# Latent attention: the order in which a head's four query blocks are taken

### What is the reference?

```python
def causal_attention(q, k, v):
    ...
    def one_block(args):
        q_blk, blk = args
        s = jnp.einsum('bhqd,bhkd->bhqk', q_blk, kt,
                       preferred_element_type=jnp.float32) * scale
        qpos = blk * Q_BLOCK + jnp.arange(Q_BLOCK)
        s = jnp.where(kpos[None, :] <= qpos[:, None], s, -jnp.inf)
        p = jax.nn.softmax(s, axis=-1).astype(vt.dtype)
        return jnp.einsum('bhqk,bhkv->bhqv', p, vt)

    out = lax.map(one_block, (qb, jnp.arange(nb)))
```

### What was edited?

The units of a head are taken in the order fourth, first, third, second block instead of first to fourth. The order of the engines' loops, the buffers and the waits stay as they are, but for the wait on `pv_done` in `turn_out`, which stays with the first unit of a head.

```diff
@@ -373,6 +373,10 @@
             c = 32 + 16 * (h // 4) + 4 * b + h % 4
             return qstat[:, c:c + 1]
 
+        def unit2(u):
+
+            return u // NB, (3, 0, 2, 1)[u % NB]
+
         def head_at(u):
 
             return u // NB if 0 <= u < MH * NB and u % NB == NB - 1 else None
@@ -910,16 +914,16 @@
 
 
             def soft(u):
-                h, b = divmod(u, NB)
+                h, b = unit2(u)
                 act.wait_ge(bias_ready, 32 + u + 1)
                 p = prob2[:, u % 4, 0:(b + 1) * P]
                 act.activation(p, p, ACT.Exp, bias=stat[:, 16 + u % 4:17 + u % 4], scale=q_scale(h, b),
                                accum_out=stat[:, 20 + u % 4:21 + u % 4]).then_inc(exp_done, 1)
 
             def turn_out(u):
-                h, b = divmod(u, NB)
+                h, b = unit2(u)
                 act.wait_ge(p_turned, 32 + u + 1)
-                if b == 0 and h >= 2:
+                if u % NB == 0 and h >= 2:
                     act.wait_ge(pv_done, NB + h - 1)
                 act.activation(pT2[h % 2][:, 0:b + 1, b * P:(b + 1) * P],
                                pb[2 + u % 2][:, 0:(b + 1) * P].rearrange("p (k q) -> p k q", q=P), ACT.Copy).then_inc(pt_act, 1)
@@ -2110,7 +2114,7 @@
                     lo(M_OUT + 1)
                 if 1 <= u <= MH * NB:
                     invert_sum(32 + u - 1)
-                    scale_probs(32 + u - 1, prob2[:, (u - 1) % 4, 0:((u - 1) % NB + 1) * P])
+                    scale_probs(32 + u - 1, prob2[:, (u - 1) % 4, 0:(unit2(u - 1)[1] + 1) * P])
                 if head_at(u - LAG - 3) is not None:
                     h = head_at(u - LAG - 3)
                     dve.wait_ge(att_hi, NB + h + 1)
```

### Where does the old version spend its time?

The page is one execution under the profiler, slowest core; times in us unless marked ns, Lnnn a source line. Parts: engine busy times, 40 slices in busy tenths (PEclk is TensorE's granted clock), DMA queues, the critical chain, the costliest instruction groups (busy, mean ns, idle before and its releaser), DMA issues.

```text
span 2621.0 us, 29179 instructions
## 1 busy us (share of the span) xinstructions
PE 2519.8 (96%) x10874; PEld 1783.7 (68%) x10874; DVE 1153.9 (44%) x1747; ACT 745.2 (28%) x1036; POOL 30.5 (1%) x26
## 2 busy tenths in 40 slices
PE   7989879999998799999999999999999999999999
PEld 2777533333333588888888888888887566888887
DVE  5776432222224544435544433444436455544432
ACT  3126311001002333323333323333223435433321
POOL 0000000000001100000000000000000000000000
PEclk9999989999999899999899999999999999999999
DMA  6650549999995132322233322333322120322332
GB/s 245 202 190 13 209 176 421 422 422 422 422 422 233 64 97 96 106 99 84 65 96 96 114 99 75 96 96 96 111 89 84 54 72 10 95 96 96 105 101 74
DMA packets 81001, 403.97 MB, mean 154 GB/s; under 512 B 9000, under 2 KB 9384, under 8 KB 56112
## 3 DMA queue, kind: packets, MB, share of 16 engines
q1 hardware_dynamic: 80944, 403.22, 42.2%
HBM read 401.08 MB, written 2.10 MB: 154 GB/s over the span
## 4 chain that ended last, share of the span: by engine, by line
PE 88%; DVE 5%; DMA 3%; ACT 2%; issue 1%; POOL 0%; SPq 0%; DVEq 0%; ACTq 0%; POOLq 0%
PE pair L949 21%; PE pair L951 21%; PE pair L950 21%; PE pair L1167 9%; PE pair L1193 4%; PE pair L1133 2%; PE pair L1154 2%; DMA stage<-in_w_in 2%; ACT wH L565 1%; PE pair L1478 1%; PE pair L1348 1%; DMA adaw<-in_w_ada 1%; PE pair L1071 1%; DVE acc L1562 1%; PE pair L1462 1%
## 5 line engine op out<-in xcount | busy, mean ns | idle before, releaser
L1502 DVE TENSOR_TENSOR wL<-stage,wH 128x1024 fp32r<-128x1024 f32 (+2 forms) x303 | 393.6, 1300 | 833.4 <-ACT wH L565 833.2
L949 PE MATMUL pair<-hH,wH 128*128 128x512 f32 x1688 | 668.3, 396 | 24.4 <-DVE gf L1861 8.5
L950 PE MATMUL pair<-hL,wH 128*128 128x512 f32 x1688 | 660.6, 391 | 0.0
L951 PE MATMUL pair<-hH,wL 128*128 128x512 f32 x1688 | 660.2, 391 | 0.0
L565 ACT ACTIVATE wH<-stage 128x1024 fp32r<-128x1024 f32 (+2 forms) x303 | 337.9, 1116 | 877.3 <-PE pair L951 800.3
L949 PEld LDWEIGHTS pair<-hH,wH 128*128 128x128 f32 x1688 | 319.1, 189 | 103.2 <-DVE gf L1861 10.1
L950 PEld LDWEIGHTS pair<-hL,wH 128*128 128x128 f32 x1688 | 319.2, 189 | 67.6 <-issue 2.6
L951 PEld LDWEIGHTS pair<-hH,wL 128*128 128x128 f32 x1688 | 319.1, 189 | 67.4
L949 PE MATMUL pair<-gH,wH 128*128 128x512 f32 x704 | 273.9, 389 | 0.0
L950 PE MATMUL pair<-gL,wH 128*128 128x512 f32 x704 | 273.9, 389 | 0.0
L951 PE MATMUL pair<-gH,wL 128*128 128x512 f32 x704 | 273.9, 389 | 0.0
(11 more groups left out here) (284 smaller groups left out, 2172.7 us busy)
## 6 DMA issues: line engine op xcount, KB each, us to landing
ring<-in_experts SPq DMA_DIRECT2D x192, 1024.0 KB, 18.4
stage<-in_gate SPq DMA_DIRECT2D x88, 512.0 KB, 3.6
stage<-in_up SPq DMA_DIRECT2D x88, 512.0 KB, 3.6
stage<-in_down SPq DMA_DIRECT2D x64, 704.0 KB, 4.0
adaw<-in_w_ada SPq DMA_DIRECT2D x48, 512.0 KB, 5.6
stage<-in_w_in SPq DMA_DIRECT2D x18, 512.0 KB, 6.8
stage<-in_mla_in SPq DMA_DIRECT2D x9, 512.0 KB, 3.6
stage<-in_q_up SPq DMA_DIRECT2D x12, 384.0 KB, 2.9
```

Source lines behind the costliest of these rows:

```text
L949: pe.matmul(ps, lh, rh, start=first, stop=False)
L950: pe.matmul(ps, lh, rl, start=False, stop=False)
L951: return pe.matmul(ps, ll, rh, start=False, stop=last)
L1502: dve.tensor_tensor(wL[:, n % 2, 0:w], stage[:, n % STAGE, 0:w], wH[:, n % 2, 0:w], ALU.subtract).then_inc(strip_lo, 1)
```

### How fast was the old version?

| what | value |
|---|---|
| median time (3 runs, 2622.1 to 2623.67) | 2622.24 us |
| profiled execution: its time, its span | 2622.83 us, 2621.0 us |
| PE, DVE, ACT busy over the span | 2519.8, 1153.9, 745.2 us |
| scores of a 256-, 384-, 512-column block on the chain of waits | 0.43 + 0.43, 0.65 + 0.65, 0.86 + 0.86 us |
| transposes of a 384-, 512-column block on that chain | 0.33, 0.44 us |
| product with V of one head on that chain | 2.38 or 2.39 us |
| from one product with V to the next on that chain | 7.80 us |
| ScalarE copy to pT2 of 128 and of 256 columns | 0.26, 0.36 us |
| ScalarE store of a head's high part; VectorE scaling of 512 columns | 0.59, 0.49 us |
| first score of the attention, last product with V starts (timeline) | 2147.54, 2210.80 us |

### Did it help?

Run time stayed within half a per cent, up by 0.42%.

| | before | after |
|---|---|---|
| median time | 2622.17 us (6 runs) | 2633.12 us (6 runs, 2631.16 to 2637.98) |
| ratio to before, 95% interval | 1 | 1.0042 [1.0029, 1.0055] |
| span of the profiled execution | 2621.0 us | 2633.6 us |
| PE, DVE, ACT busy over the span | 2519.8, 1153.9, 745.2 us | 2525.0, 1153.9, 743.3 us |
| start of the first score to first product with V | 2147.54 to 2159.49: 11.95 us | 2150.21 to 2163.42: 13.21 us |

The kernel became slower by 10.95 us, 0.42%. Inside the attention the two profiled executions differ by 1.26 us in the fill, 9.13 us in the six steps, and -0.47 us in the drain, 9.92 us in all. The profiled execution of after also reached the attention 2.67 us later, in code that the change does not touch; that part of the two spans' difference is not put down to the change.

A forecast was written before the change was run, and what follows sets the result against it. The prediction took TensorE to bound the attention stage, with waits, fill and drain moving the time. Six heads give 11.2 us, the first about 1.4, the drain returns 0.3: +12.3 us, so 2634.5 us, range 2629 to 2638.

The forecast's parts named there:

- The loop through VectorE and ScalarE: Attention, per head: late 384-column maximum starts the product with V 5.55 us after the opening scores, TensorE arriving earlier; 1.86 us.
- TensorE as the bound of the stage: Attention stage: matmuls busy 53.28 of 53.30 us, one head every 7.80 us; only waits, fill and drain move the time.
- The rival, 0.65 us a head for the shorter cover: Product with V: path 2.17 us, cover 1.52; with VectorE's 384-column maximum on time, 2625.4 us, not slower; within 0.2% 0.08.
- Fill and drain: Attention's ends: the first head, without a store, adds about 1.4 us; the drain, ending on a smaller copy, returns 0.3.
- the forecast's arrival of TensorE at 3.69: Attention, per head: TensorE is ready for the product with V 3.69 us after the opening scores.

### Why was the prediction right?

**The main cause.** In each head the product with V waits for the ScalarE copy of the head's last unit, and that copy stands behind the exponential of the next head's third unit. With the fourth block first, that unit's maximum starts late: VectorE first takes the maxima of the 512-column and the 128-column block, scales the 512 columns once their exponential is there, and subtracts a head's low part. The step from product to product rose from 7.80 to 9.32 us, 9.13 us over the six full steps, where the medians differ by 10.95. With the copy put ahead of the exponential and nothing else changed, the step was 7.73 us and the kernel took 2621.01 us, against 2622.91 us for the kernel before and 2621.77 us for the old order with the same exchange: the whole loss was gone from the measured time.

**The loop through VectorE and ScalarE: right in its links, too long by 0.34 us a head.** The forecast was 1.86 us a head; measured was 9.32 - 7.80 = 1.52. Both times that follow are counted from the end of the opening scores, those of the next head's first unit. The forecast had the third unit's maximum at about 3.6 us and the product at 5.55 us, which is 3.58 and 1.97 us from maximum to product; they came at 3.38 (2180.10 - 2176.72) and 5.34 us (2182.06 - 2176.72). So the end of the path was right, 1.96 us, and the way to the maximum 0.20 us too long. The forecast added durations end to end: the exponential with its sum 0.90, the copy 0.26 and the store 0.59 us would end at 2179.66, but these rows overlap and the store ended at 2179.47; and the maximum started 0.61 us, not 0.69, after the subtraction did. The other 0.13 us comes from mixing two readings. From one product to the end of the next opening scores the forecast took 2.39 + 1.72 = 4.11 us from the chain of waits, and to VectorE another 0.20 us, read in the timeline from the start of the next transpose. In the chain of the kernel after, the scores end at 2176.89 and the maximum starts at 2176.92, 4.18 us behind the product's start at 2172.74, against 4.31 forecast.

**TensorE as the bound of the stage: too simple.** The prediction read 53.28 us busy of 53.30 as a TensorE that bounds the stage without waits. With the copy ahead of the exponential, the old order took 7.58 us a step instead of 7.80, so 0.22 us of each old step was a wait under matmul rows that read as fully busy. The weight loads of the product showed it: before the change they stood idle for 0.52 us until the copy, and 0.29 us with the copy put ahead. Over half of it was in the prediction's own sum, a path of 2.39 us from the third unit's scores to the product against 2.27 us of other work that covers it, and those 0.12 us were passed over as nothing. The Trainium skill, Perfetto Trace Analysis, section Identifying the Most-Contended Engine, says that TensorE's matmul busy share is no good measure of how near it is to its limit, and names the share of weight loads as one of two to read in its place. The traces agree: over six steps the matmuls read 100% in the kernel before and in the old order with the exchange, while weight loads went from 30.24 / 46.79 = 65% to 30.26 / 45.45 = 67%, and to 29.45 / 55.92 = 53% with the change. The reason that this section of the Trainium skill gives, that pipelined instructions look smaller in a trace, is another case than this one, where the rows hid a wait and read too full.

**The rival, 0.65 us a head for the shorter cover: its condition did not come about.** The prediction said that it would end as not slower if VectorE took the third unit's maximum on time, about 2.4 us behind the opening scores. It came at 3.38. With VectorE's subtraction taken one iteration later and nothing else changed, the condition was nearly met, 2.73 us (2185.07, with the opening scores ending at 2182.34); even then the step was 8.67 us, 0.87 above 7.80, because the exponentials and copies queued up on ScalarE. And with the last two blocks put back in their old order, which lengthens the cover, the step was still 9.19 us.

**Fill and drain: right in sign.** The fill, from the first score to the first product, grew by 1.26 us (forecast about 1.4), and the drain, from the seventh product to the eighth, shrank by 0.47 us (forecast 0.3). The attention's sum, 9.92 us in the traces, is 2.4 us below the 12.3 forecast, and the over-sized steps make 11.2 - 9.13 = 2.1 of that. The medians differ by 10.95 us, with an interval of 7.6 to 14.4 us (0.29 to 0.55%). The 1.0 us between that and the traces is not located, and it lies well inside the interval; that the forecast time, 2634.5 us, is only 1.4 us from the measured 2633.12 is in part luck.

**What the prediction did not name.** Transposes also started late. The last ones ahead of the product, those of the next head's opening block, start 3.73 us behind the opening scores after the change (2180.45), where the forecast's arrival of TensorE at 3.69 less the 0.44 us that they take gives 3.25. The kernel has them wait for the copy that frees one of their two PSUM banks, and that copy ended at 2180.31; the profile names no releaser here, so this is read from the code and the times. With the copies put ahead they started at 3.26. With the change they do not set the product's start, since the copy that it waits for started at 2181.65, later than all of them.

### What carries over to other kernels?

In a pipeline whose engines take their work in order, as these did, the order of the work sets which instruction stands in front of which: for each consumer follow not only its producer but what its producer queues behind, through every engine, and compare that path with the work that covers it. Here, opening each head with its longest unit delayed the later units on VectorE and ScalarE, and what hurt was that a copy which closed one head was queued behind an exponential of the next. When an instruction that finishes old work and one that starts new work share an engine, try the old one first, if the new one's input may be late: here that was worth 12 us in the new order, and in the old order nothing that is clear of the noise.

### What did the runs show of the hardware?

ScalarE took its instructions in the order of the program even where a later one was ready: after the change the 256-column copy had its transposes by about 2179.5 us (they start at 2179.12 in the trace and take 0.41 us) and started at 2181.65, behind the 384-column exponential. The Trainium skill, TensorE: Matmul & The Clock Gate, section Architectural detail, says that ScalarE's and VectorE's queues are strictly first in, first out; this trace agrees.

A matmul stream can read as busy for 46.79 of 46.79 us and still hold 1.34 us of removable waiting in six steps. Matmul rows in such a stretch read longer instead of leaving a gap: the eight matmuls of one product read 2.42 us in the kernel before and 2.32 us in the old order with the copy put ahead. The weight loads ahead of the product show the wait as idle time, 0.52 us until the copy against 0.29 us.
